# Moving a background summing of weights and one GELU in a two-block transformer kernel, and giving two more splits to GpSimd

## The chip, the cores and the metric

The kernel runs on one core of one Trainium2 chip. The metric is the device time of that core in microseconds (us); lower is better. The engines are called by the letters of the profile: PE is TensorE (PEld its weight loads), DVE is VectorE, ACT is ScalarE, POOL is GpSimd, SP is SyncE, which here only issues transfers.

## The reference, cut to what matters

Two blocks are computed one after the other for 512 tokens of width 1024, in float32. The first block mixes a stick-breaking attention, a pooling and a gated branch, and has a feed-forward layer of width 4096. The second block is the one that the change touches:

```python
q_x, k_x, v_x, hy_x = split(modulate(rmsnorm(x)) @ w_in)      # and ctx
attn = diff_attention(rope(q_x), rope(k_x), v_x)               # 4 heads, two maps each
z = v                                                          # "hyena", 2 orders
for n, gate in enumerate((x1, x2)):
    z = gate * (long_conv(z, k_f[:, n]) + skip[n] * z)         # through a Fourier transform
x = x + g_a * (concat(attn, rmsnorm(z)) @ w_out)
a, b = split(modulate(rmsnorm(x)) @ ffn_w_up)                  # 1024 -> 2 x 2816
x = x + g_f * ((gelu(short_conv(a)) * b) @ ffn_w_down)         # 2816 -> 1024
return rmsnorm(x) * final_norm
```

## The kernel before

**Weights.** All weights are streamed in units of 128x1024 float32 (512 KB), in one fixed order (`UNITS`, written out by `plan()`). A unit is loaded by SP into one of four `raw` buffers. ACT copies it to a rounded high half `wh` (L1356), then DVE (L2043) or POOL (L2823) subtracts to get the low half `wl`; there are four slots of each. PE computes a product as three matmuls (high by high, high by low, low by high; L536). The list `POOL_LOW` names the units whose low half POOL makes; DVE makes the others. SP may load into a `raw` buffer as soon as the low half of the unit four places before is made, and it issues strictly in order. ACT may write a slot when PE has begun the unit three places before. Every engine walks its own program in order, so an instruction that waits holds all behind it.

The tables of the Fourier transform (`dft_f`, `dft_i`, the list `PRE`) come with both halves ready made; POOL itself issues their loads straight into `wh` and `wl` (`load_pre`, L2833 and L2834). In the second order (o = 1) there are four such units: forward 0 and 1; forward 2 and inverse 0; forward 3 and inverse 1; inverse 2 and 3. POOL issues the load of the second and then, as its next instructions, that of the third.

**The second block's feed-forward layer.** The columns are taken in tiles m of 128. Tiles 0 to 3 are multiplied as usual. Tiles 4 to 11 and 12 to 21 (`RUNS`) use a scheme with seven half-width products in place of eight, whose weight operands are a, b, c, d (quarters of the weights as they are) and the sums ac, cd, acd and abcd. Two half-products share a unit; here this is called a pair unit (`DUOS`, 63 of them, 28 in the first run). In a tile's turn PE does abcd(m-1), cd(m), a(m-1), acd(m), d(m), b(m-1), ac(m-1). `d(m)` adds into the bank of `cd(m)`, so it waits until ACT has copied that bank (`keep_cd`, L1940). `up_conv` on DVE (L2708, six instructions) is the short convolution, after which ACT does `gelu` (L1920), DVE the gate (L2714), ACT the high half (`gated_high`, L1926), POOL the low half (`gated_low`, L3052). A pair unit is loaded as two 256 KB transfers with lines of 2 KB; other units have lines of 4 KB.

**The summing.** The four sums are not computed by an engine: POOL issues transfers from DRAM to DRAM, plain copies and accumulating ones (`sum_weights(run, step)`, six steps, eight transfers for each run, lines of 8 KB; 2 MB a transfer in run 0, 2.5 MB in run 1). Each step first waits on POOL until the transfers of the steps before have landed (L2841). The first pair unit that holds a sum waits for all eight of its run (L3115). Steps 0, 2 and 4 copy, steps 1, 3 and 5 accumulate; steps 0 and 1 are two transfers.

Before the change run 0 is summed during the first block's `w_ff_out` product (steps 0 to 3) and behind it (4 and 5), and run 1 during the second block's attention (0 to 4) and after the Fourier part (5).

Of the kernel before, what the change touches and what calls it, by code (L numbers as in the profile page):

```python
# [178 lines left out]
for _n, (_kind, _x, _) in enumerate(LOADS):  # L179
# [9 lines left out]
POOL_LOW = [u for u in range(NU) if u not in PRE and (  # L189
    u < 2 or AT["w_in_2", 0, 1536][0][0] + SLOTS - 1 <= u < AT["w_out_2", 0, 0][0][0] + SLOTS - 1  # L190
    or any(u == AT[x][0][0] for x in (((0, 1, 2), 0, 0), ((1, 1, 2), 0, 0), ("w_ff_in", 0, 0)))
    or u in DUOS and DUOS.index(u) % 7 in (2, 5) and u not in DUOS[:3] + DUOS[28:31])]
KT = range(8)


# [97 lines left out]
def program(nc, a):  # L293
    ctx = ExitStack()
    with ctx:
# [14 lines left out]
        def sem(name):  # L310
            return signal(name)[0]
# [69 lines left out]
        def T(k, n=S):  # L381
            return TMP[:, k, 0:n]
# [98 lines left out]
        def duo_ahead(f, m):  # L481
            return AT[f, m, 0][0][0] + SLOTS - 1
# [859 lines left out]
        def scalar_program(engine):  # L1342
# [4 lines left out]
            def weights(upto):  # L1347

                while done[0] <= min(upto, NU - 1):
                    u = done[0]  # L1350
                    if u not in PRE:
                        i, n = RAW_AT["unit", u, 0], UNITS[u][2]
                        e.wait_ge(*landed(i))
                        if u >= SLOTS:
                            e.wait_ge("w_used", u - SLOTS + 1)
                        act(WH[u % SLOTS][:, :n], RAW[i % RAWS][:, :n], ACT.Copy).then_inc(sem("w_hi"), 1)  # L1356
                    done[0] += 1
# [560 lines left out]
            def gelu(m):  # L1918
                e.wait_ge("uc_v", 7 * m + 6)
                act(T(m % 4), T(m % 4), ACT.Gelu).then_inc(sem("up_g"), 1)  # L1920
# [21 lines left out]
            def keep_abcd(m):  # L1942
                e.wait_ge(*PART("abcd", m))
                if m > run[0]:
                    e.wait_ge(*ADDED("c", m - 1))
                act(P5C[:, :], PS[:, BANK["up", m, 0], LEFT_HALF], ACT.Copy).then_inc(sem("part_cp"), 1)

            for first_m, count in ((0, 12), (12, 10)):
                run = RUNS[first_m > 0]
                for m in range(first_m, run[0]):  # L1950
                    weights(unit("ffn_w_up_2", 0, 2816 + m * P) + SLOTS - 1)
                    centre(m)
                    gelu(m)
                    gated_high(m, first_m)
                    for i in ((0, 1), (2, 3), (4,), ())[m]:
                        turned_high(i)
                weights(duo_ahead("cd", run[0]))
                keep_cd(run[0])
                weights(duo_ahead("d", run[0]))
                for m in run[1:]:  # L1960
                    weights(duo_ahead("abcd", m - 1))
                    keep_abcd(m - 1)
                    weights(duo_ahead("cd", m))
                    keep_cd(m)
                    if m - 2 in run:
                        gelu(m - 2)
                    if m - 2 in run:
                        gated_high(m - 2, first_m)
                    weights(duo_ahead("a", m - 1))
                    weights(duo_ahead("acd", m))  # L1970
                    weights(duo_ahead("d", m))
                    weights(duo_ahead("b", m - 1))
                    centre(m - 1)
                    weights(duo_ahead("ac", m - 1))
                m = run[-1]
                weights(duo_ahead("abcd", m))
                keep_abcd(m)
                gelu(m - 1)
                gated_high(m - 1, first_m)
                weights(unit("ffn_w_down_2", first_m * P, 0) + SLOTS - 1)  # L1980
                weights(duo_ahead("b", m))
                centre(m)
                gelu(m)
                gated_high(m, first_m)
                if first_m:
                    tables("sqrt_and_others")
                for n in range(2):
                    weights(unit("ffn_w_down_2", (first_m + count - 1) * P, n * S) + SLOTS - 1)
                    for i in range(4 if first_m else 0):
                        q = 4 * n + i  # L1990
                        if q == 7:

                            for c, s in ((0, 7), (1, 12)):
                                cols = slice(256 * c, 256 * c + 256)
                                e.wait_ge("dn_xv", 2 + c)
                                act(T(3)[:, cols], half(X, 3, 1)[:, cols], ACT.Square,
                                    accum_out=NL[:, s:s + 1]).then_inc(sem("dn_sq"), 1)
                            root(NL[:, 19:20], NL[:, 11:12], D, "nl_v", 8).then_inc(sem("nl_rt"), 1)
                            e.wait_ge("nl_v", 9)
                            e.wait_ge("fin_y", 1)  # L2000
                            act(half(Y, 3, 0), half(Y, 3, 0), ACT.Copy, scale=NL[:, 23:24]).then_inc(sem("fin_a"), 1)
                            e.wait_ge("fin_a", 1)
                            engine.dma_start(a["out"][3 * P:4 * P, 0:S], half(Y, 3, 0)).then_inc(sem("d_out"), 16)
                            continue
                        e.wait_ge(*X_READY("dn", q))
                        act(T(q % 4), half(X, i, n), ACT.Square,
                            accum_out=NL[:, 2 * i + n:2 * i + n + 1]).then_inc(sem("dn_sq"), 1)
                        if n:
                            root(NL[:, 16 + i:17 + i], NL[:, 8 + i:9 + i], D, "nl_v", 2 * i + 1).then_inc(sem("nl_rt"), 1)
# [801 lines left out]
        def gpsimd_program(engine):  # L2811
# [155 lines left out]
            for q in range(32):  # L2967
                e.wait_ge("ff_hi", q + 1)
                tt(FFl[:, q % 16, :], T(2 + q % 2), f32(FFh[:, q % 16, :]), ALU.subtract).then_inc(sem("ff_lo"), 1)  # L2969
                if q == 1:  # L2970
                    put_spectrum(0, 1)
                if q == 15:
                    for step in range(4):
                        sum_weights(0, step)

            e.wait_ge("p_ff", 32)
            load_tables(1, 0)
            sum_weights(0, 4)
            sum_weights(0, 5)
            e.wait_ge("w_used", TAIL["w_ff_out"])  # L2980
            load_tables(1, 1)
            for i in range(0, 8, 4):
# [20 lines left out]
                tt(x, x, T(r % 2), ALU.add).then_inc(sem("rp_add"), 1)  # L3003


            sum_weights(1, 0)
            mine = [u for u in range(PRE[2] + 1) if u > unit("w_in_2", 0, 0) and (u in POOL_LOW or u in PRE)]
            for i, u in enumerate(mine):
                weights(u)
                if i in (0, 3, 4, 6):  # L3010
                    sum_weights(1, (0, 3, 4, 6).index(i) + 1)
            for o in range(2):
                for f in range(4):
                    n = 4 * o + f
# [12 lines left out]
                if o == 0:  # L3027
                    weights(unit("w_in_2", 0, 1536 + 9 * P) + SLOTS - 1)
                    weights(unit("w_in_2", 0, 1536 + 10 * P) + SLOTS - 1)
            sum_weights(1, 5)  # L3030


            weights(unit("w_out_2", 3 * P, 0) + SLOTS - 1)
            for q in range(6):
                x = half(X, q % 4, q // 4)
                e.wait_ge("o2_v", q + 1)
                e.wait_ge("d_xb", 16)
                tt(x, x, T(q % 4), ALU.add).then_inc(sem("o2_xp"), 1)


            for hf in range(2):
# [6 lines left out]
            def gated_low(m, first_m):  # L3048
                e.wait_ge("ug_hi", m + 1)
                if m == 4:  # L3050
                    e.wait_ge("t_lo", 4)
                tt(FFl[:, m - first_m, :], T(m % 4), f32(FFh[:, m - first_m, :]), ALU.subtract).then_inc(sem("ug_lo"), 1)  # L3052
# [12 lines left out]
            for first_m, count in ((0, 12), (12, 10)):  # L3065
                run = RUNS[first_m > 0]
                if first_m == 0:
                    shared_sums()
                    for m in range(run[0]):
                        gated_low(m, 0)  # L3070
                weights(duo_ahead("d", run[0]))
                for m in run[1:]:
                    weights(duo_ahead("cd", m))
                    if m - 2 in run:
                        gated_low(m - 2, first_m)
                    weights(duo_ahead("ac", m - 1))
                gated_low(run[-1] - 1, first_m)
                weights(duo_ahead("b", run[-1]))
                gated_low(run[-1], first_m)
                for q in range(6 if first_m else 8):  # L3080
                    x = half(X, q % 4, q // 4)
                    c = (8 if first_m else 0) + q
                    e.wait_ge("dn_v", c + 1)
                    e.wait_ge("n4_xn", 4)
                    e.wait_ge("o2_xv", 2)
                    e.wait_ge("dn_xp", c - 7)
                    tt(x, x, T((4 if first_m else 0) + q % 4), ALU.add).then_inc(sem("dn_xp"), 1)
# [325 lines left out]
```

## Time and profile before

| | |
|---|---|
| three runs | 1448.28, 1443.46, 1449.64 us; median 1448.28 |
| profiled execution | 1448.28 us, of which 1446.6 us is the span from first to last instruction; 1.7 us lie around it |
| PE busy | 1429.1 us, 99% of the span |
| DVE, ACT, POOL busy | 60%, 45%, 25% |
| granted PE clock, mean | 0.997 |
| moved by DMA | 243 MB, 168 GB/s on average |

All times below count from the start of the span. A line of the timeline reads: start, duration, engine, line of the code, operation, output<-inputs, number of instructions, and in brackets how long the engine was idle before and what released it. Matmuls overlap; the distance between two starts is the time that one costs.

### The profile page before, as it was taken

What the parts mean: (1) busy time and instruction counts of PE and PEld (TensorE: products, weight loads), DVE (VectorE), ACT (ScalarE), POOL (GpSimd) and SP (SyncE); (2) the same over time, 40 slices, a digit from 0 to 9 for tenths busy, and PEclk for the clock granted to TensorE, in tenths of its full rate; (3) what the DMA queues carried; (4) which work ended last, traced back from release to release, by engine and by line L of the source; (5) the groups of instructions that cost most, each with busy time, mean ns of one, the idle gap of its engine ahead of it and who ended that gap; (6) DMA issues with size and microseconds to landing.
All of it is one profiled execution on the core that took longest, in us unless ns stands there. A gap on an engine that the chain in (4) does not pass through costs nothing.

```text
span 1446.6 us, 19430 instructions
## 1 busy us (share of the span) xinstructions
PE 1429.1 (99%) x7644; PEld 1206.5 (83%) x7644; DVE 873.9 (60%) x1321; ACT 657.0 (45%) x1048; POOL 366.8 (25%) x315
## 2 busy tenths in 40 slices
PE   9999999999999999999999999999999999999998
PEld 7777778888888888788888888888889899899987
DVE  6455766444477633565438437778757787348854
ACT  6535773233453412334336326665435565236642
POOL 1263211102032200122013422215624142124312
PEclk9999999999999999999999999999999999999999
DMA  8351116654255599656935458854653455345531
GB/s 269 122 170 63 59 44 215 211 167 148 101 200 169 173 292 280 206 182 190 302 109 184 155 188 213 216 198 146 218 160 105 144 177 173 102 130 176 179 128 59
DMA packets 72740, 243.15 MB, mean 168 GB/s; under 512 B 8455, under 2 KB 9384, under 8 KB 67658
## 3 DMA queue, kind: packets, MB, share of 16 engines
q1 hardware_dynamic: 61274, 181.22, 38.3%
q0 software_dynamic: 9744, 55.05, 13.5%
q10 hardware_dynamic: 1632, 5.64, 1.0%
q8 instruction: 61, 1.00, 0.3%
q14 instruction: 29, 0.24, 0.1%
HBM read 229.28 MB, written 50.35 MB: 193 GB/s over the span
## 4 chain that ended last, share of the span: by engine, by line
PE 88%; DVE 4%; DMA 4%; ACT 3%; issue 1%; POOL 0%; SPq 0%; ACTq 0%; DVEq 0%
PE PS L536 86%; DMA raw<-in_ws 3%; PE PS L549 2%; DVE wl L2043 1%; ACT wh L1356 1%; DVE TMP L2708 1%; DVE TMP L2091 0%; DMA X<-in_x 0%; ACT th L1934 0%; ACT HTh L1378 0%; DVE HTl L2059 0%; DVE tl L2718 0%; DVE TMP L2553 0%; DVE TMP L2514 0%; DVE TMP L2714 0%
## 5 line engine op out<-in xcount | busy, mean ns | idle before, releaser
L2043 DVE TENSOR_TENSOR wl<-raw,wh 128x1024 fp32r<-128x1024 f32 x222 | 299.0, 1351 | 302.6 <-ACT wh L1356 302.3
L1356 ACT ACTIVATE wh<-raw 128x1024 fp32r<-128x1024 f32 x255 | 266.7, 1054 | 236.8 <-PE PS L536 144.1
L536 PE MATMUL PS<-HTh,wh 128*128 128x512 f32 (+1 forms) x944 | 348.3, 370 | 3.8 <-DVE wl L2043 2.8
L536 PE MATMUL PS<-HTl,wh 128*128 128x512 f32 (+1 forms) x944 | 345.3, 367 | 0.0
L536 PE MATMUL PS<-HTh,wl 128*128 128x512 f32 (+1 forms) x944 | 341.2, 367 | 0.0
L536 PEld LDWEIGHTS PS<-HTh,wh 128*128 128x128 f32 x944 | 178.7, 189 | 39.3 <-issue 11.4
L536 PEld LDWEIGHTS PS<-HTl,wh 128*128 128x128 f32 x944 | 178.8, 189 | 27.3 <-DVE HTl L2059 0.7
L536 PEld LDWEIGHTS PS<-HTh,wl 128*128 128x128 f32 x944 | 176.4, 189 | 29.5 <-DVE wl L2043 0.2
L536 PE MATMUL PS<-wh,FFh 128*128 128x512 f32 (+1 forms) x442 | 170.0, 385 | 0.1
L536 PE MATMUL PS<-wl,FFh 128*128 128x512 f32 (+1 forms) x442 | 169.9, 384 | 0.0
L536 PE MATMUL PS<-wh,FFl 128*128 128x512 f32 (+1 forms) x442 | 169.8, 384 | 0.0
L2823 POOL TENSOR_TENSOR wl<-raw,wh 128x1024 fp32r<-128x1024 f32 x33 | 82.4, 2499 | 149.7 <-ACT wh L1356 128.8
L536 PE MATMUL PS<-th,wh 128*128 128x256 f32 x360 | 102.6, 285 | 3.3 <-ACT p1c L1940 3.3
L536 PE MATMUL PS<-tl,wh 128*128 128x256 f32 x360 | 102.4, 284 | 0.0
L536 PE MATMUL PS<-th,wl 128*128 128x256 f32 x360 | 102.4, 284 | 0.0
L536 PEld LDWEIGHTS PS<-wh,FFh 128*128 128x128 f32 x442 | 83.1, 188 | 17.0 <-DVE wl L2043 0.5
L536 PEld LDWEIGHTS PS<-wh,FFl 128*128 128x128 f32 x442 | 83.0, 188 | 16.5
L536 PEld LDWEIGHTS PS<-wl,FFh 128*128 128x128 f32 x442 | 83.0, 188 | 16.3
L2969 POOL TENSOR_TENSOR FFl<-TMP,FFh 128x512 fp32r<-128x512 f32 x32 | 43.4, 1355 | 160.1 <-ACT FFh L1591 160.1
L536 PEld LDWEIGHTS PS<-th,wh 128*128 128x128 f32 x360 | 69.6, 193 | 3.6 <-ACT p1c L1940 3.5
L536 PEld LDWEIGHTS PS<-tl,wh 128*128 128x128 f32 x360 | 69.7, 194 | 0.1
L536 PEld LDWEIGHTS PS<-th,wl 128*128 128x128 f32 x360 | 69.7, 194 | 0.0
(359 smaller groups left out, 2328.7 us busy)
## 6 DMA issues: line engine op xcount, KB each, us to landing
raw<-in_ws SPq DMA_DIRECT2D x232, 512.0 KB, 4.6
raw<-sums SPq DMA_DIRECT2D x72, 256.0 KB, 2.9
sums<-in_up POOLq DMA_DIRECT2D x6, 2560.0 KB, 21.1
raw<-in_up SPq DMA_DIRECT2D x54, 256.0 KB, 3.0
sums<-in_up POOLq DMA_DIRECT2D x6, 2048.0 KB, 18.0
sums<-sums POOLq DMA_DIRECT2D x2, 2560.0 KB, 12.9
taps<-TMP SPq DMA_DIRECT2D x16, 256.0 KB, 2.4
tab<-in_spec POOLq DMA_DIRECT2D x8, 512.0 KB, 5.8
```

What stands on the lines that cost most here:

```text
L536: return nc.tensor.matmul(out, l, r, start=start, stop=stop, skip_group_check=True)
L549: return nc.tensor.transpose(out, in_, IDENT)
L1356: act(WH[u % SLOTS][:, :n], RAW[i % RAWS][:, :n], ACT.Copy).then_inc(sem("w_hi"), 1)
L2043: tt(WL[k][:, :n], RAW[RAW_AT["unit", u, 0] % RAWS][:, :n], f32(WH[k][:, :n]), ALU.subtract).then_inc(sem("lo_dve"), 1)
L2708: stt(z[:, do], ps[:, di], pp("ffn_conv_w_2", 22 * w + m), z[:, do], ALU.mult, ALU.add).then_inc(sem("uc_v"), 1)
L2823: tt(WL[k][:, :n], RAW[RAW_AT["unit", u, 0] % RAWS][:, :n], f32(WH[k][:, :n]), ALU.subtract).then_inc(sem("lo_pool"), 1)
L2969: tt(FFl[:, q % 16, :], T(2 + q % 2), f32(FFh[:, q % 16, :]), ALU.subtract).then_inc(sem("ff_lo"), 1)
```

## The change

Four edits, all of them in the order of work; nothing is computed otherwise.

1. `POOL_LOW` gets the third pair unit of each run (the unit with cd and a of the second tile), which DVE split before.
2. In ACT's turn of a tile, `gelu(m - 2)` stands before `weights(duo_ahead("cd", m))` and `keep_cd(m)`, no longer behind them.
3. Run 0's summing moves from the first block to the second: step 0 behind the RoPE additions, steps 1, 2, 3 behind the entries 0, 3 and 5 of the list `mine`, step 4 behind the list, step 5 in the Fourier part between the two orders, right behind the load of the second table unit of order 1 and ahead of the third.
4. Run 1's summing moves later too: step 0 behind the Fourier part, step 1 behind the additions of `w_out_2`, step 2 behind `gated_low(1)`, steps 3, 4, 5 in run 0's loop of tiles, at m = 5, 7 and 9.

```diff
-    or u in DUOS and DUOS.index(u) % 7 in (2, 5) and u not in DUOS[:3] + DUOS[28:31])]
+    or u in DUOS and DUOS.index(u) % 7 in (2, 5))]
...
                     keep_abcd(m - 1)
+                    if m - 2 in run:
+                        gelu(m - 2)
                     weights(duo_ahead("cd", m))
                     keep_cd(m)
-                    if m - 2 in run:
-                        gelu(m - 2)
...
-                if q == 15:
-                    for step in range(4):
-                        sum_weights(0, step)
             e.wait_ge("p_ff", 32)
             load_tables(1, 0)
-            sum_weights(0, 4)
-            sum_weights(0, 5)
...
-            sum_weights(1, 0)
+            sum_weights(0, 0)
...
                 weights(u)
-                if i in (0, 3, 4, 6):
-                    sum_weights(1, (0, 3, 4, 6).index(i) + 1)
+                if i in (0, 3, 5):
+                    sum_weights(0, (0, 3, 5).index(i) + 1)
+            sum_weights(0, 4)
...
                     weights(unit("w_in_2", 0, 1536 + 9 * P) + SLOTS - 1)
                     weights(unit("w_in_2", 0, 1536 + 10 * P) + SLOTS - 1)
-            sum_weights(1, 5)
+                    sum_weights(0, 5)
+            sum_weights(1, 0)
...
                 tt(x, x, T(q % 4), ALU.add).then_inc(sem("o2_xp"), 1)
+            sum_weights(1, 1)
...
                         gated_low(m, 0)
+                        if m == 1:
+                            sum_weights(1, 2)
...
                     weights(duo_ahead("ac", m - 1))
+                    if m in (5, 7, 9):
+                        sum_weights(1, 3 + (5, 7, 9).index(m))
```

## Rows read from the trace of the kernel before

**Rows 1.** The page, part 1: busy time, share of the span, instructions.
```profile
PE 1429.1 (99%) x7644; PEld 1206.5 (83%) x7644; DVE 873.9 (60%) x1321; ACT 657.0 (45%) x1048; POOL 366.8 (25%) x315
```

**Rows 2.** Timeline of PE around its two longest gaps.
```profile
586.05 0.39 PE L536 MATMUL PS<-wh,FFl 128*128 128x512 f32 x1
589.25 0.47 PE L536 MATMUL PS<-HTh,wh 128*128 128x512 f32 x1 [2.81 <-DVE wl L2043]
...
1140.24 0.58 PE L536 MATMUL PS<-th,wh 128*128 128x256 f32 x1 [3.28 <-ACT p1c L1940]
```

**Rows 3.** PE by windows: length, busy (matmuls), granted clock, DMA share, GB/s.
```profile
590.00:595.00 5.00, 5.00 (x16) 0.66 0.48 142
595.00:600.00 5.00, 5.00 (x23) 1.00 0.94 342
```

**Rows 4.** The chain that ended last, around the same gaps.
```profile
571.58 15.19 DMA raw<-in_ws
...
587.88 1.24 DVE wl L2043
...
1136.49 1.22 DVE wl L2043
1137.71 0.61 DVE TMP L2714
```

**Rows 5.** Transfers from 530 to 550, by queue: packets, MB, engine share.
```profile
q0 software_dynamic: 432, 3.41, 81.9%
q1 hardware_dynamic: 424, 1.57, 21.0%
```

**Rows 6.** The same from 560 to 564, beside a plain copy.
```profile
q0 software_dynamic: 163, 1.34, 79.2%
```

**Rows 7.** Timeline of POOL: table loads, and a split in the feed-forward layer.
```profile
1014.79 0.55 POOL L2833 DMA_DIRECT2D wh<-in_wd  x1
...
1146.19 2.40 POOL L2823 TENSOR_TENSOR wl<-raw,wh 128x1024 fp32r<-128x1024 f32 x1 [5.62 <-ACT wh L1356]
```

**Rows 8.** Transfers issued from 1013.5 to 1014.6: KB, us to landing.
```profile
wl<-in_wd POOLq DMA_DIRECT2D x1, 512.0 KB, 6.7
```

**Rows 9.** Timeline of PE where it begins the third table unit.
```profile
1028.18 0.39 PE L536 MATMUL PS<-EDh,wh 128*128 128x512 f32 x1
```

**Rows 10.** POOL's queue by windows 927 to 939 and 940 to 943.
```profile
q0 software_dynamic: 298, 2.44, 99.1%
...
q0 software_dynamic: 260, 0.93, 84.8%
```

**Rows 11.** Transfers issued from 924 to 932: KB, us to landing.
```profile
sums<-in_up POOLq DMA_DIRECT2D x1, 2560.0 KB, 16.3
...
wh<-in_wd POOLq DMA_DIRECT2D x1, 512.0 KB, 11.8
```

**Rows 12.** Transfers from 1145 to 1200, in run 0's loop of tiles.
```profile
q1 hardware_dynamic: 5537, 10.08, 58.2%
```

**Rows 13.** Timeline of SP's issues in that loop.
```profile
1150.55 2.85 SPq L3118 DMA_DIRECT2D raw<-in_up  x2
```

**Rows 14.** Timeline of ACT in the turn of tile 7.
```profile
1162.74 1.05 ACT L1356 ACTIVATE wh<-raw 128x1024 fp32r<-128x1024 f32 x1
...
1166.38 0.38 ACT L1940 ACTIVATE p1c<-PS 128x256 f32<-128x256 f32 x1
1167.54 0.63 ACT L1920 ACTIVATE TMP<-TMP 128x512 f32<-128x512 f32 x1 [0.78 <-DVE TMP L2708]
```

**Rows 15.** Timeline of DVE in the same turn.
```profile
1164.96 2.54 DVE L2708 SCALAR_TENSOR_TENSOR TMP<-PS,pp,TMP 128x255 f32<-128x255 f32 x6
```

**Rows 16.** Timeline of PE: start of d(7), and of run 1's third pair unit.
```profile
1169.06 0.28 PE L536 MATMUL PS<-th,wh 128*128 128x256 f32 x1
...
1290.54 0.28 PE L536 MATMUL PS<-HTh,wh 128*128 128x256 f32 x1
```

**Rows 17.** Timeline of POOL: the additions ahead of run 1.
```profile
1283.72 6.04 POOL L3087 TENSOR_TENSOR X<-X,TMP 128x512 f32<-128x512 f32 x4 [26.63 <-DVE TMP L2798]
```

## The prediction, written before the result was known

> **What bounds the kernel now.** I read the page's busy shares first: PE is busy for 1429.1 of 1446.6 us [rows 1], so all that a change of order can give back is in the other 17.5 us and in matmuls slowed after a gap; what it can cost is open-ended, since any new wait of PE counts in full. Then the timeline of PE, where two gaps stand out: one of 2.8 us at 586, ended by a split on DVE, and one of 3.3 us at 1137, ended by ACT's copy of the cd bank [rows 2]. The windows show what follows a gap: in the 5 us after the first one PE starts 16 matmuls at a granted clock of 0.66, the two levels mixed, in the next 5 us 23 at full clock [rows 3]. At the usual 0.227 us a matmul, 22 fit into 5 us, so the slow stretch costs 6 x 0.227 = 1.4 us. The chain shows the causes [rows 4]: ahead of the first gap a weight load that took 15.2 us; ahead of the second DVE's split of a pair unit (1136.49), standing between the short convolution and the gate of tile 3. Last I read the transfers, because the load of 15.2 us runs beside the summing.
>
> **How the queues share.** From 530 to 550 two queues are full: the summing's (q0, POOL) with 432 packets of 8 KB and SP's (q1) with 424 of 4 KB [rows 5]. So the 16 DMA engines take one packet of each in turn, whatever the size. An accumulating packet costs 0.819 x 16 x 20 / 432 = 0.61 us, a 4 KB load packet 0.210 x 16 x 20 / 424 = 0.16 us; loads get 1.57 MB in 20 us, 79 GB/s. A plain copy's packet costs half, 0.792 x 16 x 4 / 163 = 0.31 us [rows 6]. Within q0 the order is that of issue: 8 KB packets alone up to 939, 3.6 KB ones alone (0.93 MB in 260) from 940 [rows 10]. Of the transfers issued from 924 to 932, the accumulating one takes 16.3 us, the table load issued behind it 11.8 [rows 11], though it is a fifth of the size.
>
> **Part by part.**
>
> *Run 0's summing leaves the first block.* The first gap goes: 589.25 - 586.05 - 0.23 = 3.0 us of idle time [rows 2] and 1.4 us of slow matmuls. **-4.4 us.** Steps 4 and 5, which stood behind it, held nobody up. Its steps 0 to 3 take the places of run 1's in the attention, which cost PE nothing there and were a quarter larger: **0**. Step 4, a copy, falls between table loads; it ends before the next one is issued: 0.
>
> *Step 5 of run 0 goes ahead of a table load.* POOL issues the third table unit of order 1 at 1014.79 [rows 7], right behind the second; step 5 now stands between. In q0's order the third waits for all of it. The second unit's low half lands 6.7 us after an issue at about 1014.3 [rows 8], at 1021.0, and its last packets leave the queue about 1020. Step 5 is 2 MB in 256 packets, 16 for each DMA engine: 16 x 0.61 = 9.8 us. Beside it SP loads two spectra of 512 KB, 16 packets for each engine by turns: 16 x 0.16 = 2.5 us. So q0 is free at 1032.3. The third unit's two halves are 256 packets of 4 KB; at 0.848 x 16 x 3 / 260 = 0.157 us [rows 10] that is 2.5 us, and a last us to land: 1035.7. PE begins that unit at 1028.18 [rows 9]: 7.5 us of idle time, and 1.4 us of slow matmuls as after the first gap. Nothing covers it, as the convolution's chain behind it starts from PE. **+8.9 us.** Bounds: 5 us if the spectra are through early and there is no slow stretch, 12 us if packets under accumulation cost more.
>
> *Run 1's summing moves later.* Step 0 (copies) stands where its step 5 did and is milder by the packet: 0. Step 1 lies behind the additions, where the queues are nearly empty; beside it a load of 512 KB takes 8 x (0.61 + 0.16) = 6.2 us, less than the loads have in hand even in the denser stage below: 0, at most 1. Step 2 comes at tile 1: 0. POOL waits for each earlier step, but they are by then long landed. Steps 3 and 5, accumulating, fall into run 0's loop of tiles, where SP alone moves 10.08 MB in 55 us [rows 12], 183 GB/s, in packets of 2 KB that cost 0.582 x 16 x 55 / 5537 = 0.092 us. By turns with the summing, an engine does one packet of each in 0.70 us; the step's 320 packets take 20 turns, 14 us, and in that time the loads get 0.66 MB where they want 2.6. The place: POOL issues step 3 behind its split of 1146.19 [rows 7], at 1148.6, and its packets start 2 to 4.5 us later. The pair unit whose loads SP issues from 1153.1 on [rows 13], the second of the row, needs 16 turns, 11.2 us, from about 1155, and one to land, so it is there near 1167.1; ACT wants it at 1162.74 [rows 14]. From there the work is serial: ACT's split 1.0, DVE's split 1.2 [rows 4], the convolution 2.5 [rows 15], GELU 0.6, the next split 1.0, keep_cd 0.4 [rows 14]: 1173.8, where PE wants d(7) at 1169.06 [rows 16]. That is 4.7 us, and 1.4 of slow matmuls: 6.1. Step 5 meets the same pattern four tiles later. **+12.2 us** for both. Bounds for each: 0, if equal bytes are taken in turn and not equal packets (the unit then needs 8 turns of 0.79 us and lands at 1161.5); 7.3, if the packets start at once and catch the unit before too. The two kinds of packet known are 8 and 4 KB and share one to one, so I take one to one. Step 4 copies: a pair unit then takes 16 x (0.31 + 0.09) = 6.4 us, and 1162.74 - 1153.1 = 9.6 are in hand: 0.
>
> The Trainium skill, DMA: Bandwidth & Descriptors, section on queues, rings and completion order, says that a DMA engine goes round its queues "at packet granularity", and that such a packet may hold several descriptors. By it small loads would gain nothing from being small, and the sum stays as it is; with equal bytes it would be 12.2 us less.
>
> *GELU ahead of the split and of keep_cd.* In tile 7's turn the convolution of tile 5 ends at 1167.50 [rows 15], GELU starts at 1167.54, while ACT has done the split, and keep_cd at 1166.38, before it [rows 14]. Turned round, ACT waits until 1167.54, then 0.54 for GELU, 0.95 for the split (ACT's instructions overlap by 0.1), 0.36 for keep_cd and 0.04 to signal: PE begins d(7) at 1169.44, not 1169.06. +0.4 us in each turn of this kind; it recurs every second tile (7, 9, 11 and 15, 17, 19, 21), the others have no split there and wait for PE anyway. Two of the seven lie within the stalls above: 5 x 0.4 = **+2.0 us.** Bounds 0 and 3.
>
> *Third pair units to POOL.* Run 0: DVE's split at 1136.49 goes, but the gate after it also waits for GELU, which ends at 1137.2 or so; the gate moves from 1137.71 [rows 4] by 0.3 to 0.4: **-0.3 us** off the second gap, whose slow stretch stays. POOL has the low half at about 1142.6, before PE's 1144. Run 1: POOL's four additions end at 1283.72 + 6.04 = 1289.76 [rows 17], the split takes 2.40 [rows 7], so 1292.2; PE begins the unit at 1290.54 [rows 16]. **+1.7 us**; bounds 1.6, and 4.3 if DVE's splits hold it up (1.2) and a slow stretch follows (1.4).
>
> **The sum.** -4.4 + 8.9 + 12.2 + 2.0 - 0.3 + 1.7 = +20.1 us on the profiled execution's span of 1446.6: 1466.7, and with the 1.7 us around it **1468.4**. That execution took 1448.28, which is also the median of the runs.
>
> **The rivals.**
> - *Only the table load stalls*: the eight loads and slots in hand cover steps 3 and 5 (equal bytes, or a later start). GELU then costs 2.7. -4.4 - 0.3 + 8.9 + 2.7 + 1.7 = +8.6: 1456.9.
> - *Only the loop of tiles stalls*: q0 lets the table load pass. The order in q0 speaks against it [rows 10, 11]. +11.2: 1459.5.
> - *Not slower: the loads in hand cover everything*. Place: the third table unit and the pair units are ready when PE comes. Price: -4.4 - 0.3 + 2.7 + 1.7 = -0.3: 1448.0. It decides if step 5's packets pass in under 5 us; they need 9.8 even alone.
> - *Faster: both old gaps go* and nothing new comes: -4.4 and, for the second, 3.3 + 1.4: 1439.2. Against it: all of the second gap but 0.3 us comes of work that isn't moved.
>
> **Chances.** The forecast 0.55, only the table load 0.20, only the loop 0.07, not slower 0.13, faster 0.05. What a measurement can tell here is about 0.5%, 7.2 us: faster 0.05, same 0.16, slower 0.79. The range reaches from the not-slower case to the forecast with the upper bounds of two terms: 1448 to 1478. The forecast's own range is 1461 to 1477.
>
> **What would show it.** In the profile after: no gap of PE at 586, DMA rates there under 200 GB/s; a new gap of PE at about 1024 (all times shifted by -4.4), of 7 to 8 us, with wh or wl from in_wd as what ended it, and landing times of that load near 20 us where 7 to 9 were; loads of pair units of 10 us and more beside steps 3 and 5, where 3 were, and behind them gaps of 4 to 5 us that end with p1c L1940; gaps of 0.4 us with the same releaser in every second tile; one of 1.7 us behind POOL at the start of run 1. The forecast is wrong if q0's order isn't that of issue, or if the 2 KB packets get more than their turn.

## The result: slower, by almost twice what was forecast

The changed kernel takes 1484.79 us, median of 4 runs (1484.43 to 1485.36), against 1448.86 for the kernel before in the same job (4 runs, 1443.46 to 1449.64). The ratio is 1.0256, with a 95% interval of 1.0231 to 1.0282: slower by 36 us. The forecast was 1468.4, range 1448 to 1478; the time lies 6.8 us above the range. The profiled execution has a span of 1484.1 us, 37.5 over that of before.

Part 1 of the page after (busy us, share, instructions), which answers to [rows 1]:

```profile
PE 1439.5 (97%) x7644; PEld 1215.6 (82%) x7644; DVE 876.9 (59%) x1319; ACT 656.9 (44%) x1048; POOL 380.7 (26%) x317
```

PE's busy time grew by 10.4 us with the same 7644 matmuls, so 10 of the 37.5 us are matmuls at the lower clock, and 27 are idle time. The timeline of PE, for [rows 2], shows where; each row begins with the start of the first matmul after a gap:

```profile
1032.30 0.80 PE L536 MATMUL PS<-EDh,wh 128*128 128x512 f32 x1 [8.92 <-DMA wl<-in_wd]
...
1146.91 0.39 PE L536 MATMUL PS<-th,wh 128*128 128x256 f32 x1 [2.92 <-ACT p1c L1940]
...
1177.17 0.39 PE L536 MATMUL PS<-th,wh 128*128 128x256 f32 x1 [2.61 <-DVE wl L2043]
...
1183.12 0.58 PE L536 MATMUL PS<-th,wh 128*128 128x256 f32 x1 [3.87 <-ACT p1c L1940]
...
1207.59 0.39 PE L536 MATMUL PS<-th,wh 128*128 128x256 f32 x1 [1.69 <-ACT p1c L1940]
...
1236.91 0.58 PE L536 MATMUL PS<-th,wh 128*128 128x256 f32 x1 [8.91 <-ACT p1c L1940]
...
1323.53 0.36 PE L536 MATMUL PS<-HTh,wh 128*128 128x256 f32 x1 [2.50 <-POOL wl L2823]
...
1370.94 0.38 PE L536 MATMUL PS<-th,wh 128*128 128x256 f32 x1 [0.59 <-ACT p1c L1940]
```

The gap at 586 is gone: from 570 to 577 the loads of units take 4.2 us where one took 15.2 [rows 4]. Both kernels run the same matmuls in the same order, so for each the difference of its two start times can be taken; where this delay changes, time was lost or won.

| place (time after) | change of the delay | forecast |
|---|---|---|
| first gap, 566 to 590 | -5.0 | -4.4 |
| third table unit, 1021 to 1046 | +12.0 | +8.9 |
| second old gap, 1147 | -0.3 | -0.3 |
| run 1's step 3, 1168 to 1190 | +9.7 | +6.1 |
| step 4, 1199 to 1208 | +1.9 | 0 |
| step 5, 1223 to 1247 | +11.9 | +6.1 |
| third pair unit of run 1, 1316 to 1329 | +4.2 | +1.7 |
| GELU, four turns of run 1 | +3.0 | +1.6 |
| all (of the forecast's five turns of GELU, one more 0.4) | +37.5 | +20.1 |

Every place but step 4, which was put at 0, was named ahead as a loss, and nearly every size was too small. First the table load. The transfers issued from 1010 to 1011 are the third unit's two halves, right behind step 5 (KB each, us to landing):

```profile
wh<-in_wd POOLq DMA_DIRECT2D x1, 512.0 KB, 20.4
wl<-in_wd POOLq DMA_DIRECT2D x1, 512.0 KB, 21.3
```

The forecast had 20.9 us from the issue to the landing of the second half (1014.79 to 1035.7); that half landed 21.8 us after the first was issued. The windows of PE behind it answer to [rows 3] (length, busy and count, granted clock, DMA share, GB/s):

```profile
1026.00:1030.00 4.00, 0.00 (x0) 0.76 1.01 355
1030.00:1034.00 4.00, 1.70 (x4) 0.50 1.04 385
1034.00:1038.00 4.00, 4.00 (x10) 0.50 0.02 7
1038.00:1042.00 4.00, 4.00 (x22) 0.96 0.00 0
...
1147.00:1151.00 4.00, 4.00 (x21) 0.57 0.01 4
1151.00:1155.00 4.00, 4.00 (x36) 1.00 0.83 267
...
1183.00:1187.00 4.00, 3.88 (x18) 0.50 0.11 20
1187.00:1191.00 4.00, 4.00 (x30) 0.81 1.00 353
```

The lower of PE's two clock levels reads as 0.50 here, and 0.57 is a mixture of both. After the gap of 8.9 us PE runs at 0.50 until 1038, some 6 us of work; after the gap of 2.9 at 1147 the mixed stretch is over by 1151. The delay behind the long gap is 12.0 - 8.9 = 3.1 us, where I had carried over the 1.4 of the short gap at 586.

In the loop of tiles the transfers from 1161 to 1169 answer to the forecast's turns:

```profile
q0 software_dynamic: 179, 1.47, 88.0%
q1 hardware_dynamic: 180, 0.34, 12.9%
```

One packet of 8 KB for one of 2 KB: 0.34 MB in 8 us is 43 GB/s for the loads. The Trainium skill, DMA: Bandwidth & Descriptors, section on queues, rings and completion order, has the engine change queues at the granularity of packets; with these sizes the trace agrees, 179 to 180. The later transfer of each of two pair units, the one issued at 1157.3 and the one at 1160.2, for [rows 13]:

```profile
raw<-in_up SPq DMA_DIRECT2D x1, 256.0 KB, 17.4
...
raw<-sums SPq DMA_DIRECT2D x1, 256.0 KB, 15.7
```

What follows stands on ACT and DVE (three rows of ACT, two of DVE, three of ACT), for [rows 14, 15]:

```profile
1174.80 1.06 ACT L1356 ACTIVATE wh<-raw 128x1024 fp32r<-128x1024 f32 x1 [8.84 <-DMA raw<-in_up]
1175.76 0.76 ACT L1915 ACTIVATE TMP<-PS,pp 128x512 f32<-128x512 f32 x1
1176.43 1.05 ACT L1356 ACTIVATE wh<-raw 128x1024 fp32r<-128x1024 f32 x1
```
```profile
1177.51 1.23 DVE L2043 TENSOR_TENSOR wl<-raw,wh 128x1024 fp32r<-128x1024 f32 x1 [0.39 <-ACT wh L1356]
1178.65 2.54 DVE L2708 SCALAR_TENSOR_TENSOR TMP<-PS,pp,TMP 128x255 f32<-128x255 f32 x6
```
```profile
1181.22 0.63 ACT L1920 ACTIVATE TMP<-TMP 128x512 f32<-128x512 f32 x1 [3.48 <-DVE TMP L2708]
1181.76 1.04 ACT L1356 ACTIVATE wh<-raw 128x1024 fp32r<-128x1024 f32 x1
1182.70 0.37 ACT L1940 ACTIVATE p1c<-PS 128x256 f32<-128x256 f32 x1
```

This is the serial chain of the prediction with one unit more at its head. All times here are 6.8 us later than in the kernel before, so the unit that the prediction followed (issued from 1153.1) is the second of the two. ACT stood 8.8 us for the first, whose split and the copy behind it (L1915) come ahead of the chain: 8.3 us from ACT's start to PE at 1183.12, where 6.7 had been worked out. PE, too, first waits 2.6 us for that unit, at 1177.17.

### The profile page after: what moved, and what is told of

Read it like the earlier page. It is cut to its first block, busy times and chain, and to the rows that moved or that the text cites. A ratio compares the mean times of both kernels' runs of the same rounds, so it can differ in the third digit from the quotient of the medians.

```text
span 1484.1 us, 19430 instructions
## 1 busy us (share of the span) xinstructions
PE 1439.5 (97%) x7644; PEld 1215.6 (82%) x7644; DVE 876.9 (59%) x1319; ACT 656.9 (44%) x1048; POOL 380.7 (26%) x317
## 4 chain that ended last, share of the span: by engine, by line
PE 82%; DVE 6%; DMA 5%; ACT 4%; issue 2%; POOL 1%; SPq 0%; ACTq 0%; DVEq 0%; POOLq 0%
PE PS L536 79%; PE PS L549 3%; DMA raw<-sums 2%; ACT wh L1356 2%; DVE TMP L2708 2%; DVE wl L2043 2%; DMA wl<-in_wd 1%; DMA raw<-in_up 1%; POOL wl L2823 1%; DVE TMP L2091 0%; POOL X L3089 0%; ACT th L1934 0%; ACT HTh L1378 0%; ACT p1c L1940 0%; DVE HTl L2059 0%
## 5 line engine op out<-in xcount | busy, mean ns | idle before, releaser
L2823 POOL TENSOR_TENSOR wl<-raw,wh 128x1024 fp32r<-128x1024 f32 x35 | 88.9, 2543 | 180.8 <-ACT wh L1356 159.9
L536 PE MATMUL PS<-th,wh 128*128 128x256 f32 x360 | 106.5, 296 | 22.0 <-ACT p1c L1940 19.4
L536 PE MATMUL PS<-th,wl 128*128 128x256 f32 x360 | 105.4, 293 | 0.0
L536 PEld LDWEIGHTS PS<-th,wh 128*128 128x128 f32 x360 | 72.6, 202 | 24.0 <-ACT p1c L1940 21.1
L536 PEld LDWEIGHTS PS<-tl,wh 128*128 128x128 f32 x360 | 72.8, 202 | 0.1
## 6 DMA issues: line engine op xcount, KB each, us to landing
sums<-sums POOLq DMA_DIRECT2D x2, 2560.0 KB, 12.7
```

What stands on the lines that cost most here:

```text
L536: return nc.tensor.matmul(out, l, r, start=start, stop=stop, skip_group_check=True)
L2823: tt(WL[k][:, :n], RAW[RAW_AT["unit", u, 0] % RAWS][:, :n], f32(WH[k][:, :n]), ALU.subtract).then_inc(sem("lo_pool"), 1)
```

## Experiments

Each kernel was profiled and timed in 5 rounds beside the kernel before. Where theories differ by a few us, the shift of PE against the kernel it was made from decides, as the executions of the kernel before themselves differ (1443.1 to 1453.6 us in these jobs): the first gap comes in some of them only. A shift is read from one profiled execution of each kernel. The profiled execution of before has it, those of gelu_alone and early_copy, which don't touch that stage, don't; pool_splits_alone has one of 2.0 us at 566.

### The three parts alone

`gelu_alone`, on the kernel before:

```diff
+                    if m - 2 in run:
+                        gelu(m - 2)
                     weights(duo_ahead("cd", m))
                     keep_cd(m)
-                    if m - 2 in run:
-                        gelu(m - 2)
```

> The kernel before with the GELU edit alone. In the changed kernel the shift of PE grows by 0.5 to 0.9 us in each of the tiles 15, 17, 19 and 21, 4.0 us in run 1. Theory A (the exchange of GELU and keep_cd costs this by itself): tiles 7, 9 and 11 of run 0 and 15 to 21 of run 1 pay the same without the other edits: 7 turns of 0.6 to 0.85 us, +4 to +6 us. Theory B (the forecast's price, 0.4 us a turn): +2.8 us, and the rest of what run 1 lost comes from the third pair units given to GpSimd. Theory C: ACT's order costs nothing alone, because PE's own order covers it; 0.

Ratio 1.0022 (1.001 to 1.0034). The delay grows by 0.5, 0.85 and 0.9 us in run 0 and by 0.5, 0.85, 0.85 and 0.85 in run 1: 5.2 us (3.4 by the medians, which hold more or less of the first gap). Run 1's four turns are 3.0 us here and in the changed kernel alike, and not the 4.0 that was expected: a part of the third pair unit's loss had been counted to them. One of these turns, in the timeline of PE:

```profile
1375.81 0.39 PE L536 MATMUL PS<-th,wh 128*128 128x256 f32 x1 [0.59 <-ACT p1c L1940]
```

Theory A holds: 0.75 us a turn on average and not 0.4. The gap itself is 0.6 where 0.4 was worked out.

`pool_splits_alone`, on the kernel before:

```diff
-    or u in DUOS and DUOS.index(u) % 7 in (2, 5) and u not in DUOS[:3] + DUOS[28:31])]
+    or u in DUOS and DUOS.index(u) % 7 in (2, 5))]
```

> The kernel before with the list of GpSimd's splits alone changed (the third pair unit of each run). Theory A: -0.3 us at the old second gap and +3.3 us at the start of run 1, where PE waits for GpSimd's split of the third pair unit: 0.9 us of that wait because this split takes 3.3 us beside DVE's work instead of 2.4, and 1 us of slow matmuls behind it; +3.0 us in all. Theory B: the changed kernel's later additions delay the split; alone it costs what was forecast, 1.7, so +1.4 us in all. Theory C: the split on GpSimd costs nothing where no other edit makes anything late; 0.

Ratio 1.0011 (0.9998 to 1.0025); by the shift -0.2 at the second old gap and +4.2 at the start of run 1 (1.7 in all by the medians), where PE shows the same gap as in the changed kernel:

```profile
1292.18 0.36 PE L536 MATMUL PS<-HTh,wh 128*128 128x256 f32 x1 [2.49 <-POOL wl L2823]
```

Theory A in kind: the price, 4.2 us in both kernels, doesn't depend on the other parts. It is the gap of 2.5 and 1.7 us of slow matmuls behind it. In the changed kernel POOL's row of this split is

```profile
1320.06 3.32 POOL L2823 TENSOR_TENSOR wl<-raw,wh 128x1024 fp32r<-128x1024 f32 x1
```

3.32 us where [rows 7] have 2.40. DVE does the same work beside it in 1.71 instead of 1.23; but it does so in the kernel before as well, where POOL's additions end at 1289.76 [rows 17] and no split follows them. DVE's row in the changed kernel and in the kernel before:

```profile
1319.47 1.71 DVE L2043 TENSOR_TENSOR wl<-raw,wh 128x1024 fp32r<-128x1024 f32 x1 [0.20 <-ACT wh L1356]
...
1289.14 1.71 DVE L2043 TENSOR_TENSOR wl<-raw,wh 128x1024 fp32r<-128x1024 f32 x1 [0.20 <-ACT wh L1356]
```

The Trainium skill, SBUF — State Buffer, section on who interferes with whom, says that a DVE instruction with two SBUF inputs and a GpSimd one that reads SBUF shut each other out of a shared port. The trace agrees: all rows named here are of that kind, DVE's is 0.5 us longer beside the additions, and POOL's split, which starts while DVE's is under way, is 0.9 us longer. Only these 0.9 us come with the change.

`summing_alone`: only the moves of sum_weights.

> The kernel before with only the moves of the summing. Theory A (the parts add up): the changed kernel's 37.6 us less GELU's and the split's parts: first gap -5.0, step 5 of run 0 ahead of a table load +12.0, step 3 in the loop +9, step 4 +1.6, step 5 +11, run 1 otherwise 0: +28 to +30 us. Theory B (the stalls in the loop are as long as they are only because GELU stands ahead of keep_cd and the splits on GpSimd share a port with DVE): steps 3 to 5 cost the forecast's 12 us and not 23, so +19 us. Theory C (the summing is covered, and the other two edits cost the time): 0 or below.

Ratio 1.0143 (1.0124 to 1.0162), span 1467.9. Against an execution with the first gap the shift is -5.1 there, +12.7 at the table load, +5.1 at step 3, +1.6 at step 4, +7.0 at step 5, and nothing else: 21.4 us. PE in the loop of tiles:

```profile
1176.83 0.38 PE L536 MATMUL PS<-th,wh 128*128 128x256 f32 x1 [1.45 <-DVE wl L2043]
...
1183.09 0.39 PE L536 MATMUL PS<-th,wh 128*128 128x256 f32 x1 [2.71 <-DVE PS L2743]
...
1225.81 0.38 PE L536 MATMUL PS<-th,wh 128*128 128x256 f32 x1 [3.39 <-DVE wl L2043]
...
1232.08 0.38 PE L536 MATMUL PS<-th,wh 128*128 128x256 f32 x1 [1.64 <-DVE PS L2743]
```

Theory A, that the parts add up, falls, and B is nearest (21.4 us where it had 19): the loop costs 13.7 us here and 23.6 in the changed kernel. No gap in the loop ends with the copy p1c. Alone, the parts cost 21.4 + 5.2 + 4.0 = 30.6; the whole costs 37.5. Some 7 us belong to a pair of parts.

### Which pair

`after_old_gelu_order`: the changed kernel with the GELU edit undone.

> The changed kernel with GELU behind keep_cd again, as before. The three parts alone cost 21.4 (summing), 5.2 (GELU) and 4.0 us (splits) by the shift of PE, counted against an execution with the first gap; the whole costs 37.6, so 7.0 us lie in a pair. Theory A (the pair is GELU and the late pair units: with GELU first, keep_cd waits for the late unit's whole chain, convolution and GELU included): all of 7.0 and 5.2 go: -12.2 us, span about 1472, gaps behind steps 3 and 5 of 1.4 to 3.4 us that no longer all end with p1c. Theory B (the pair is the splits given to GpSimd, which slow DVE's by the shared port, and the late units): only 5.2 go, span about 1479.

Span 1470.3, ratio to before 1.0177 (1.0154 to 1.02). From 1160 on the delay shrinks by 13.1 us (by the medians the whole is 10.8 us less), and the gaps behind steps 3 and 5 are those of summing_alone:

```profile
1181.71 0.39 PE L536 MATMUL PS<-th,wh 128*128 128x256 f32 x1 [2.73 <-DVE PS L2743]
...
1223.97 0.39 PE L536 MATMUL PS<-th,wh 128*128 128x256 f32 x1 [3.19 <-DVE wl L2043]
```

Theory A: 10.1 of the 13.1 us are won in the loop, which then costs 13.4 us, as in summing_alone, though the splits on GpSimd are still there. GELU ahead of keep_cd costs 5.2 us where all loads are in time and 13 where pair units are late. With keep_cd first, ACT copies the bank at once, and the late unit's convolution runs beside PE's work; with GELU first, the copy waits for it.

### Is it the order in GpSimd's queue?

`step5_behind_table`: the changed kernel, with

```diff
                     weights(unit("w_in_2", 0, 1536 + 10 * P) + SLOTS - 1)
+                    weights(unit("dft_f", 128, 0, 1) + SLOTS - 1)
                     sum_weights(0, 5)
```

> The changed kernel with step 5 of run 0 issued behind the third table load of order 1 instead of ahead of it, nothing else. Theory A (one queue, in order of issue): the gap of 8.9 us at 1032 and the slow matmuls behind it go, 12 us less than the changed kernel: about 1473 us. The fourth table load, issued some 9 us later, may wait for what is left of the step, at most 2 us. Theory B (the step takes the DMA engines' time from the table load wherever it stands within a few us): the gap stays at 5 us or more, and under 5 us are won. Theory C (the delay was for the next table load as well, so it only moves): the gap appears one table unit later and nothing is won.

Ratio 1.022 (1.0201 to 1.0239), span 1479.9: only 4.2 us less. The third load now lands in 8.7 us, as before the change, and has no gap. But:

```profile
1036.23 0.77 PE L536 MATMUL PS<-ysh,wh 128*128 128x512 f32 x1 [6.01 <-DMA wl<-in_wd]
```

The gap is now at the fourth table unit, so my estimate of 2 us for it failed, and C is nearest. `step5_behind_all_tables` was to place the step behind the fourth load too.

> The changed kernel with step 5 of run 0 issued behind the fourth table load of order 1. The run with the step behind the third had its third table load in 8.7 us and no gap there, but the fourth took 14.1 us and PE had a gap of 6.0 us at it: 3.9 us won of 12. Theory A (the step delays whatever is issued behind it in GpSimd's queue, and only that): no table load is behind it any more, both gaps go, -12 us against the changed kernel's profiled execution: span about 1472. Theory B (two full queues slow the loads of the stage anyway): the fourth load is still late, under 6 us are won. Theory C (GpSimd is held at step 0 of run 1 until this step has landed, and with it the splits behind): the gap comes back at 1035 to 1050 on GpSimd's work.

Ratio 1.0213 (1.019 to 1.0236), span 1479.3. It did not do what it was for. The step was put into turn f = 1 of the loop, and the fourth load is issued in turn f = 2: step at 1016.24, load at 1020.09, 13.8 us to landing, the same gap (5.2 us). It repeats the run before it. Put right in `step5_behind_fourth`:

```diff
-                    sum_weights(0, 5)
...
                     if f < 3:
                         weights(unit("dft_f", 128, f * P, o) + SLOTS - 1)
+                        if (o, f) == (1, 2):
+                            sum_weights(0, 5)
```

> The changed kernel with step 5 of run 0 truly behind the fourth table load of order 1. In the run meant to do this the fourth load was issued at 1020.09, after the step (1016.24), because the call the step was put behind does not reach the fourth unit; the load took 13.8 us and the gap at it 5.2. Theory A (the step delays only what stands behind it in GpSimd's queue): both table gaps go, 12 us less than the changed kernel's profiled execution, span about 1472. Theory B (the stage's loads are late under any accumulation, whatever the order): a gap of 3 us or more stays at 1022 to 1036. Theory C (GpSimd then waits for the step before step 0 of run 1 and is late with its own work): a gap behind POOL near 1045 to 1060.

Ratio 1.0169 (1.0154 to 1.0183), span 1472.2. The delay falls by 12.0 us from 1021 to 1034, and behind it changes by 0.1 us in all. The transfers issued from 1016 to 1024, the step and the fourth unit's two halves:

```profile
sums<-in_up POOLq DMA_DIRECT2D x1, 2048.0 KB, 14.4
wh<-in_wd POOLq DMA_DIRECT2D x1, 512.0 KB, 4.1
wl<-in_wd POOLq DMA_DIRECT2D x1, 512.0 KB, 4.8
```

The step took 18.4 us in the changed kernel, beside the two spectra; here it starts when these have landed, takes 14.4 and costs nothing. Theory A: what cost time was the table load behind the step in POOL's own queue. The spectra that SP loaded beside the step were late too in the changed kernel (11.7 and 13.0 us where 6.9 and 5.2 were), but PE's gap ended with the table load.

### Packets and bytes

`packets_2k`: the changed kernel with `max_dma_last_dim=2048` in place of 8192 in all of sum_weights.

> The changed kernel with the summing's packets of 2 KB where they were 8 KB, the same bytes. Theory A (a DMA engine takes one packet of each queue by turns): a packet of the accumulation then costs about 0.16 us and a turn 0.25 instead of 0.70, a pair unit's load beside it 16 turns, 4 us and one to land, where up to 17.4 were; steps 3 to 5 stop nobody, 23.6 us less 2.6 for GELU's three turns there, -21 us. The step's own time does not fall (its bytes are the same), so the gap at the third table load stays within 3 us of its 8.9. Span about 1463. Theory B (bytes are shared evenly, or the accumulation takes the engine as long whatever its packets): loads of pair units stay at 12 to 17 us and the time within 4 us of the changed kernel's. Theory C (small packets make the accumulation much slower): the table gap grows by more than 5 us.

Ratio 1.0155 (1.0132 to 1.0179), span 1470.5: 13.6 us less, between A and B; C is out. Transfers from 1161 to 1169, and the pair units issued from 1157.5 to 1161.5:

```profile
q0 software_dynamic: 509, 1.04, 74.0%
q1 hardware_dynamic: 426, 0.79, 31.9%
```
```profile
raw<-sums SPq DMA_DIRECT2D x2, 256.0 KB, 9.4
raw<-in_up SPq DMA_DIRECT2D x2, 256.0 KB, 9.6
```

The loads get 0.79 MB in 8 us instead of 0.34, and step 5's stall is gone, step 3's down to 4.0 us; step 4's grows by 2.5, to 4.4. The counts of this window, 509 to 426, are not one to one, but SP's packets set in only during it: from 1159 to 1161 there is one, though two transfers had been issued by 1158.4. From 1163 to 1177 both queues have packets throughout:

```profile
q0 software_dynamic: 911, 1.87, 71.9%
q1 hardware_dynamic: 912, 1.67, 36.9%
```

So 2 KB packets too are taken in turn, one for one. The loads land in 9.4 us, not in 5, because their first packet comes only some 3.4 us after the issue, and because a unit waits for the one ahead of it in SP's queue, 16 turns of 0.25 us for each (14 x 16 / 911). PE begins the table unit 1.4 us later than with large packets (gap 10.3). Equal bytes are refuted for 8 KB packets by 1.47 against 0.34 MB.

`copies_in_loop`: run 1's steps 3 and 5 with `ALU.bypass` for `ALU.add`, so two additions are left out and run 1's products are of other weights.

> The changed kernel with run 1's steps 3 and 5 as plain copies of the same bytes: the additions of d and b in run 1's sums are left out, so run 1's second and fourth products are of other weights. Theory A (what costs is the accumulating packet's 0.63 us, by turns with 2 KB loads): packets of 0.31 us, so a turn of 0.40, pair units land in 8 to 10 us instead of up to 17, and steps 3 and 5 cost what step 4, a copy, costs in the changed kernel, 2 us each with GELU's turn: 9.7 + 11.9 - 4 = 17 to 18 us less, span about 1466. Theory B (bandwidth: the copies are done in half the time but leave the loads as little): loads stay at 12 us and more beside them, only for half as long: 8 to 11 us less, span about 1475.

Ratio 1.0171 (1.0157 to 1.0185), span 1472.1: 12.0 us less, outside both theories. The delays at steps 3 and 5 shrink by 8.9 and 8.1, which is A's 17; but that at step 4, a copy in both kernels, grows by 5.2:

```profile
1201.79 0.58 PE L536 MATMUL PS<-th,wh 128*128 128x256 f32 x1 [4.95 <-ACT p1c L1940]
```

Its packets met another point in the row of loads here (issued at 1180.77, and pair units of 10 to 12 us beside it). So a copy cost 2 us in one kernel and 7 in the other, in the same turn of the loop. That the point at which it begins makes the difference is read from these two traces; it was not moved by itself. The accumulation's longer packet is only a part of the loss.

### The gap that the change left

`early_copy`, on the kernel before, on ACT:

```diff
                     centre(m)
+                    if m == run[0] - 1:
+                        keep_cd(run[0])
                     gelu(m)
                     gated_high(m, first_m)
...
-                keep_cd(run[0])
+                if first_m == run[0]:
+                    keep_cd(run[0])
```

> The kernel before, with run 0's first keep_cd moved ahead of tile 3's GELU on ACT, and nothing of the change. In the profile of before PE waits 3.3 us for that copy, which stands behind GELU, a split of ACT's and, through GELU, behind DVE's convolution, though its bank was ready at 1135.4. Theory A: the second old gap goes, and the stretch of slow matmuls behind it: -4.7 us, span about 1442. Theory B (the next thing is late too: GELU and the split now come later, and d(4)'s weights with them): only 0.5 to 2 us are won. Theory C: DVE's gate of tile 3 comes later and the time stays.

Ratio 1.0005 (0.9988 to 1.0021). B in its mechanism, but nothing is won: by the shift 1.5 us are lost at this place. The copy is early, but PE then waits for the next in the row, DVE's kernel_sum (`p1c<-PS,p1c`; lines are 3 higher here), behind a split that itself waits for ACT:

```profile
1137.02 0.58 PE L536 MATMUL PS<-HTh,wh 128*128 128x256 f32 x1 [3.63 <-DVE p1c L2727]
```
```profile
1134.92 1.70 DVE L2046 TENSOR_TENSOR wl<-raw,wh 128x1024 fp32r<-128x1024 f32 x1 [0.51 <-ACT wh L1356]
1136.55 0.41 DVE L2727 TENSOR_TENSOR p1c<-PS,p1c 128x256 f32<-128x256 f32 x1
```

`early_copy_and_sum` adds the same move of `kernel_sum(run[0])` on DVE, to right behind `up_conv(m)`.

> The kernel before with run 0's first keep_cd ahead of tile 3's GELU on ACT, as in the run early_copy, and now also the first kernel_sum (the subtraction from p1c, DVE) right behind tile 3's convolution. In early_copy the gap only went from d(4) to abcd(4), which waited 3.6 us for that subtraction; it stood behind a split of DVE's that waits for ACT. Theory A: with both moved the gap goes, 3.6 us of waiting and 1.4 of slow matmuls: -4.7 us against before, span 1437 to 1442 with or without the first gap. Theory B (a third instruction in the row is as late, the splits of d(4) or abcd(4), which now come 0.4 us later): a gap of 1 to 3 us stays, -1 to -3 us.

Ratio 0.9971 (0.9958 to 0.9984): 0.3% faster. The delay falls by 4.9 us at 1135, and PE is busy without a gap from 1120 to 1147. This execution has the first gap in two pieces, ended by DVE's splits, behind unit loads of 21 to 24 us:

```profile
555.62 0.50 PE L536 MATMUL PS<-wh,FFh 128*128 128x512 f32 x1 [1.99 <-DVE wl L2046]
```

`early_and_small` adds `piece = 8192 if n else 2048` for `max_dma_last_dim`.

> The run early_copy_and_sum and besides run 0's summing, still in the first block, in packets of 2 KB instead of 8. Of the profiled executions without the moved summing, that of before has the first gap (2.8 us at 589), pool_splits_alone has one of 2.0 at 566, gelu_alone and early_copy have none. Theory A (loads of units beside the accumulation take 9 to 12 us instead of 15 to 21): that gap comes in no execution and the runs lie close together, the median 2 to 4 us below that of early_copy_and_sum. Theory B (the gap has another cause, or the packets don't matter for 4 KB loads): the same median and the same spread.

Median 1438.55 us, 5 runs from 1437.99 to 1439.45; ratio to before 0.9935 (0.9922 to 0.9947). It beats both kernels: 10 us less than before and 46 less than the changed one. The median is 6.1 us below that of early_copy_and_sum, more than expected, and the spread is 1.5 us instead of 7.6. Transfers from 533 to 547, and the loads issued in that time:

```profile
q0 software_dynamic: 904, 1.82, 73.6%
q1 hardware_dynamic: 460, 1.69, 34.8%
...
raw<-in_ws SPq DMA_DIRECT2D x6, 512.0 KB, 8.9
```

In 14 us the loads get 1.69 MB; by [rows 5] they got 1.57 in 20. Here as well 904 to 460 holds stretches in which SP had little to send (190 to 27 from 543 to 545, before which it issued nothing from 536.2 to 542.6); from 547 to 557 it is 512 packets to 512, of 2 and of 4 KB.

## Why the prediction was right and where it failed

- **First gap, -4.4: right** as a mechanism; -5.0 in the pair of profiles. Not foreseen: the gap comes in some executions only, so the medians of runs hold less of it.
- **Step 5 ahead of the table load, +8.9: right in place and cause, too small.** The landing was within 1 us of what was worked out (21.8 us for 20.9, from an issue that itself came 0.6 us later), and step5_behind_fourth wins back 12.0 us by moving the step behind the table loads. 1.4 us of the miss are idle time, 1.7 the slow stretch.
- **Steps 3 and 5 in the loop, +12.2: this term failed in its size**, 21.6 us measured. The turns (179 to 180) were as stated, and so was the chain behind a late unit: at step 5, from ACT's split at 1230.21 to PE at 1236.91, it is the 6.7 us that were worked out. Three things were too small. First, the lateness. At step 3 the unit ahead of the one followed was caught as well (17.4 us, issued at 1157.0 and 1157.3, as the step's first packets came); the prediction had that in its upper bound only. The unit that it did follow landed at 1175.95, which is 1169.2 in the times of before, 2.1 us later than worked out, and with the row of the first unit that made 6.5 us of gaps, in two pieces, for 4.7. Second, step 5 was taken for a repetition of step 3. There ACT waited 8.6 us for the caught unit (16.7 us in loading), where 4.4 had been worked out, and the gap was 8.9 us. Third, the slow stretches cost 3 us each, not 1.4.
- **Step 4, 0: wrong**, 1.9 us, of which GELU's turn is 0.5 to 0.9. The margin of 3.2 us left to a copy was not there, and copies_in_loop shows it can cost 7.
- **GELU ahead of keep_cd, +2.0: wrong in price and, above all, in kind.** It costs 0.75 us a turn alone (5.2 for seven turns), and 13 us in the company of late units. In run 1, where no load is late, the four turns cost 3.0 us for 1.6. I had left two turns out of the sum because they lay "within the stalls above"; a stall does not hide such a wait, it is made longer by it, as after_old_gelu_order shows. With the old order (summing_alone) the loop lost 13.7 us in all, step 4 included. That steps 3 and 5 are 5.1 + 7.0 = 12.1 us of it is a coincidence and no support for the +12.2, whose chain has GELU ahead of the copy.
- **Third pair units to POOL, -0.3 and +1.7:** the first is exact, the second was 4.2: POOL's split took 3.32 us and not 2.40, and the clock fell behind the gap, which cost 1.7 us more. The slow stretch stood in the bounds (4.3), and was not taken.
- **Run 0's steps 0 to 4 in the attention and run 1's 0 to 2, 0: right**; no gap beside them.

The miss of 17.4 us is in short: slow stretches +5.2, gaps at the table and behind steps 3 and 5 +7.4, step 4 +1.9, GELU's turns in run 1 +1.4 and the third pair unit +2.5, less 0.6 at the first gap and 0.4 for the fifth turn. The bounds held for the table load (12) and the third pair unit (4.3), and not for the loop (7.3 a step) nor for GELU (3). Three terms share one cause, the price of a stop, and were low together.

**Left open.** Steps 3 and 5 caught their loads at different points of a tile's turn, and so did the copy of step 4 in the two kernels; no run moves one step by itself to show how the price follows from the point at which it begins. Why SP's first packets come some 3.4 us after the issue when POOL's queue is full, no row here shows.

## What to carry to other kernels

A background transfer costs what stands behind it in its own queue, and what shares its engines in small packets. Moved behind the last urgent load of the queue it cost nothing. Cut into smaller packets it left the other queue more than twice the bytes in the loop (0.79 MB for 0.34 in 8 us). Never count a wait as free because it lies within another stall: find out whether the two are in series, as a copy that stood behind a late unit's convolution made the loss at two steps 21.6 us where it was 12.1. When one wait is removed, read the next instruction that PE needs in the same row; here the copy and the subtraction had to be moved together to win anything.

## What the runs showed of the hardware

- After gaps of 2.5 to 3.3 us the slow stretch was short (x21 in the four us after 1147, at 0.57, then full clock) and cost 1.6 or 1.7 us (4.9 won less the gap of 3.3, in early_copy_and_sum; 4.2 lost less the gap of 2.5, at the third pair unit); after a gap of 8.9 us, and after 2.6 and 3.9 close together, the clock stood at 0.50 for longer and cost 3 us.
- An accumulating packet between DRAM tensors took 0.18 us at 2 KB (0.736 x 16 x 14 / 904) and 0.63 at 8 KB (0.88 x 16 x 8 / 179): a little more per byte when small. Where both queues had packets they were taken one for one, in all four pairs of sizes: 432 to 424 (8 and 4 KB), 179 to 180 (8 and 2), 512 to 512 (2 and 4) and 911 to 912 (2 and 2).
